# Gate bias as three bf16 rows, router inside the next tile's products, own buffers in the final pass, first gather ahead of VectorE's splits

**Profile.** One profiled execution on the slowest core, in us unless ns is written; L12 is line 12 of the kernel. 1 busy time (PEld: TensorE's weight loads), 2 busy tenths in 40 slices (PEclk: granted clock), 3 DMA queues, 4 the chain that ended last, 5 costly groups with the idle time before them and its releaser, 6 DMA issues.

```text
span 1784.9 us, 27983 instructions
## 1 busy us (share of the span) xinstructions
PE 1675.9 (94%) x11032; PEld 1511.6 (85%) x11032; DVE 1011.5 (57%) x1427; ACT 775.2 (43%) x1038; POOL 311.2 (17%) x346
## 2 busy tenths in 40 slices
PE   6999999999999999999999899699999999999980
PEld 5999988899988999989999788578888888888860
DVE  5113411167763333223564433589999899898965
ACT  6222211133333233233311122277777778787850
POOL 0000300000010112211011400013233333232310
PEclk9999999999999999999999999699999999999995
DMA  6322523212132223465843312689999999999958
GB/s 191 122 75 87 177 77 124 81 56 95 56 138 102 91 88 96 125 203 174 291 143 115 110 71 71 241 289 378 376 382 374 374 377 401 390 391 380 389 194 300
DMA packets 123930, 365.69 MB, mean 205 GB/s; under 512 B 20129, under 2 KB 80097, under 8 KB 97618
## 3 DMA queue, kind: packets, MB, share of 16 engines
q1 hardware_dynamic: 103250, 312.77, 48.3%
q0 software_dynamic: 19344, 46.99, 7.2%
q10 hardware_dynamic: 1232, 4.46, 0.6%
HBM read 330.41 MB, written 68.52 MB: 224 GB/s over the span
## 4 chain that ended last, share of the span: by engine, by line
PE 89%; DVE 5%; DMA 3%; ACT 1%; issue 1%; POOL 0%; SPq 0%; DVEq 0%; POOLq 0%; ACTq 0%
PE ps L801 15%; PE ps L803 15%; PE ps L802 15%; PE ps L1197 6%; PE ps L1199 6%; PE ps L1198 6%; PE ps L1220 3%; PE ps L1222 3%; PE ps L1221 3%; PE ps L973 2%; PE ps L948 2%; PE ps L1186 2%; DVE part L2024 1%; DMA out_y_prompt<-part 1%; PE ps L874 1%; PE ps L957 1%
## 5 line engine op out<-in xcount | busy, mean ns | idle before, releaser
L801 PE MATMUL ps<-part,part 128*128 128x256 f32 (+3 forms) x1912 | 608.9, 318 | 12.3 <-DVE part L1817 8.5
L803 PE MATMUL ps<-part,part 128*128 128x256 f32 (+3 forms) x1912 | 594.3, 311 | 0.0
L802 PE MATMUL ps<-part,part 128*128 128x256 f32 (+3 forms) x1912 | 594.1, 311 | 0.0
L2024 DVE TENSOR_TENSOR part<-part,part 128x2048 fp32r<-128x2048 f32 x192 | 438.8, 2292 | 58.5 <-ACT part L1490 54.2
L1490 ACT ACTIVATE part<-part 128x2048 fp32r<-128x2048 f32 x192 | 368.2, 1919 | 122.5 <-PE ps L1199 88.6
L801 PEld LDWEIGHTS ps<-part,part 128*128 128x128 f32 x1912 | 366.5, 192 | 21.4 <-DVE part L1817 10.4
L802 PEld LDWEIGHTS ps<-part,part 128*128 128x128 f32 x1912 | 366.9, 192 | 4.6
L803 PEld LDWEIGHTS ps<-part,part 128*128 128x128 f32 x1912 | 366.1, 191 | 5.2
L1197 PE MATMUL ps<-part,part 128*128 128x512 f32 x512 | 204.6, 400 | 5.1 <-DVE part L2030 4.0
L1199 PE MATMUL ps<-part,part 128*128 128x512 f32 x512 | 201.1, 393 | 0.0
L1198 PE MATMUL ps<-part,part 128*128 128x512 f32 x512 | 200.9, 392 | 0.0
(11 more groups left out here) (238 smaller groups left out, 1930.5 us busy)
## 6 DMA issues: line engine op xcount, KB each, us to landing
part<-w_gate SPq DMA_DIRECT2D x64, 1024.0 KB, 7.8
part<-w_up SPq DMA_DIRECT2D x64, 1024.0 KB, 7.2
part<-w_down SPq DMA_DIRECT2D x64, 1024.0 KB, 7.1
part<-w_in SPq DMA_DIRECT2D x25, 1024.0 KB, 5.5
part<-x_prompt SPq DMA_DIRECT2D x16, 512.0 KB, 3.6
part<-expert_out_scratch SPq DMA_DIRECT2D x8, 1024.0 KB, 6.8
gate_scratch<-part POOLq DMA_DIRECT2D x32, 192.0 KB, 3.1
part<-gate_scratch SPq DMA_DIRECT2D x4, 1088.0 KB, 7.5
```

Source lines behind the costliest of these rows:

```text
L801: mm(out, lhs[0](k), rhs[0](k), start=(k == 0), stop=False)
L802: mm(out, lhs[0](k), rhs[1](k), start=False, stop=False)
L803: last = mm(out, lhs[1](k), rhs[0](k), start=False, stop=(k == n - 1))
L2024: tt(elo[:, off % NSPL, :], eraw[:, off % NRAW, :], ehi[:, off % NSPL, :].bitcast(F32), ALU.subtract)\
```

**Old kernel.**

| what | value |
|---|---|
| time, median of 3 runs | 1786.44 us (1785.76 to 1787.35) |
| profiled execution: its own time | 1786.94 us |
| profiled execution: span | 1784.9 us |
| TensorE busy | 1675.9 us, 94% of the span |
| VectorE busy | 1011.5 us, 57% |
| ScalarE busy | 775.2 us, 43% |
| GpSimd busy | 311.2 us, 17% |
| chain that ended last | PE 89%, DVE 5%, DMA 3%, ACT 1% |

**Reference program.**

```python
def sgu(u, v, v_norm_g, w_s, b_s):
    ...
    vn = rmsnorm(v, v_norm_g)
    vc = vn.reshape(b, s // lc, lc, A_GROUPS, A_GROUP_DIM)
    wm = jnp.tril(w_s[:, :lc, :lc])
    f = jnp.einsum('gts,bnsgc->bntgc', wm, vc) + b_s[:, :lc].T[None, None, :, :, None]
    return u * f.reshape(b, s, A_WIDTH), vn

def branch_merge(x, a_out, b_out, ga, gb, w_proj_a, w_proj_b, w_out):
    m = jax.nn.sigmoid(ga) * (a_out @ w_proj_a) + jax.nn.sigmoid(gb) * (b_out @ w_proj_b)
    return x + m @ w_out

def channel_mix(h, norm_g, w_gr, b_gr, w_er, b_er, w_gate, w_up, w_down):
    xn = rmsnorm(h, norm_g).reshape(b * s, d)
    lg = (xn @ w_gr).astype(jnp.float32) + b_gr.astype(jnp.float32)
    grp = jnp.argmax(lg, axis=-1)
    ...
    y = grouped_experts(xn, eid.reshape(-1), wt.reshape(-1), w_gate, w_up, w_down)
    return h + y.reshape(b, s, d)
```

**Modification.** The gate bias is split once on VectorE into three bf16 rows, each the rounding of what the earlier ones leave, and the rows are put on three partitions by three small transfers. The bias product in `gate_unit` then has bf16 operands of three rows in place of float32 operands of one. The router's product of the previous tile moves from after a tile's products to before their last quarter, and VectorE takes its logits before it waits for the tile. ScalarE splits the first three weight chunks right after the output stage; VectorE starts its part only after GpSimd has issued the first gather, and takes the activations' split after two chunks instead of three. The final pass has a buffer for every tile: sums go into the input's own buffer, up to four loads run ahead, and no sum waits for a store. Some semaphores are merged.

```diff
+    bsplit = Lay(l2b.at).take(3 * AG * P // 2).bitcast(BF16)[0:1, :].rearrange("p (i g t) -> p i g t", i=3, g=AG)
     wmT = l2b.take(AG, P)
     wmS = l2b.take(AG, NSAMP)
+    bias3 = l2b.take(AG * P // 2).bitcast(BF16)[0:3, :].rearrange("p (g t) -> p g t", g=AG)
...
-    yy = [lf.take(2, D) for _ in range(3)]
-    yo = [lf.take(D) for _ in range(2)]
+    yy = [lf.take(2, D) for _ in range(TILES)]
+    yo = [y[:, 0, :] for y in yy]
+    NYG = 4
...
+            if n == 4:
+                sp.wait_ge(s("bias_split"), 1)
+                for i in range(3):
+                    dma(bias3[i:i + 1], bsplit[:, i]).then_inc(s("gate_in"), 16)
...
-            if t >= 3:
-                sp.wait_ge(s("yo_ready"), t - 2)
-            dma(yy[t % 3][0:w, :, :], y_d.rearrange("(t j) d -> t j d", j=2)[col0(t):col0(t) + w]).then_inc(s(f"yg_in{t % 3}"), 16)
+            if t >= NYG:
+                sp.wait_ge(s("yo_ready"), t - NYG + 1)
+            dma(yy[t][0:w, :, :], y_d.rearrange("(t j) d -> t j d", j=2)[col0(t):col0(t) + w]).then_inc(s(YG[t % NYG]), 16)
...
-            one = cst[0:1, CONE:CONE + P]
+            one = cbf[0:3, BONE:BONE + P]
...
-            mm(out, one, bsr[0:1, g:g + 1, :].to_broadcast([1, len(tiles), P]), start=True, stop=True)
+            mm(out, one, bias3[:, g:g + 1, :].to_broadcast([3, len(tiles), P]), start=True, stop=True)
...
-        def out_half(i, half):
-            return three(bank(2 * (i % 2) + half), [lambda k, v=v: v[i % 2][:, k, :] for v in (mh, ml)],
-                         [lambda k, v=v: v[:, k, 512 * half:512 * half + 512] for v in wo], KT)
+        def out_part(i, half, k0, k1):
+            out, cols = bank(2 * (i % 2) + half), slice(512 * half, 512 * half + 512)
+            for k in range(k0, k1):
+                mm(out, mh[i % 2][:, k, :], wo[0][:, k, cols], start=(k == 0), stop=False, skip_group_check=True)
+                mm(out, mh[i % 2][:, k, :], wo[1][:, k, cols], start=False, stop=False, skip_group_check=True)
+                last = mm(out, ml[i % 2][:, k, :], wo[0][:, k, cols], start=False, stop=(k == KT - 1), skip_group_check=True)
+            return last
...
             if i >= 1:
-                out_half(i, 0)
+                out_part(i, 0, 0, KT)
                 h_transposes(i - 1)
-                last = out_half(i, 1)
+                out_part(i, 1, 0, KT // 2)
+                router(i - 1)
+                last = out_part(i, 1, KT // 2, KT)
             last.then_inc(s("out_mm"), 1)
-            if i >= 1:
-                router(i - 1)
...
+        act.wait_ge(s("out_mm"), TILES)
+        for off in range(3):
+            c_hi(0, off, first=True)
+
...
-        act.wait_ge(s("x2_st0"), 16 * 5)
-        act.wait_ge(s("x2_st1"), 16 * 4)
-        for off in range(3):
-            c_hi(0, off, first=True)
         xg_hi(0)
...
+        def split_bias():
+            dve.wait_ge(s("gate_in"), 48)
+            for i in range(3):
+                own.then_wait(cp(bsplit[:, i], bsr[0:1, :, :])) if i < 2 else \
+                    cp(bsplit[:, i], bsr[0:1, :, :]).then_inc(s("bias_split"), 1)
+                if i < 2:
+                    own.then_wait(tt(bsr[0:1, :, :], bsr[0:1, :, :], bsplit[:, i], ALU.subtract))
...
+            elif un[0] == 1 and un[1] == 1:
+                split_bias()
...
+            if t >= 1:
+                logits(t - 1)
             dve.wait_ge(s("out_mm"), t + 1)
...
-            if t >= 1:
-                logits(t - 1)
...
-        for off in range(3):
-            c_lo(0, off)
+        dve.wait_ge(s("index_used"), 1)
+        c_lo(0, 0)
+        c_lo(0, 1)
         xg_lo(0)
+        c_lo(0, 2)
         c_lo(0, 3)
...
-            dve.wait_ge(s(f"yg_in{t % 3}"), 16 * (t // 3 + 1))
-            if t >= 2:
-                dve.wait_ge(s(f"y_out{t % 2}"), 16 * (t // 2))
+            dve.wait_ge(s(YG[t % NYG]), 16 * (t // NYG + 1))
...
+            if b == 0:
+                pool.sem_inc(s("index_used"), 1)
```

More of the change, by code:

```diff
@@ L359, in _build @@
     yb = Lay(AFTER_H).take(D)
+    YG = ("yg_in0", "yg_in1", "yg_in2", "yg_in3")
     lf = Lay(0)
-    yy = [lf.take(2, D) for _ in range(3)]
-    yo = [lf.take(D) for _ in range(2)]
+    yy = [lf.take(2, D) for _ in range(TILES)]
+    yo = [y[:, 0, :] for y in yy]
+    NYG = 4
     ps = ctx.enter_context(nc.psum_tensor("ps", [P, 8, 512], F32))
@@ L780, in _ @@
             sp.wait_ge(s(f"v_st{j}"), 16 * vst_n[-1][j])
-        sp.wait_ge(s("vn_out"), 16)
+        sp.wait_ge(s("masks_in_v_out"), 32)
         for j in range(2):
@@ L850, in _ @@
             last = tr(pair(4)[:, g, :], wsp[:, g, :], ident)
-        last.then_inc(s("ws_T"), 1)
+        last.then_inc(s("spatial_mm"), 1)
         pe.wait_ge(s("spatial_ready"), 1)
         mm(ps[0:NSAMP, 6, 0:AG * NS].rearrange("p (g t) -> p g t", t=NS), cst[0:NS, CREP:CREP + NSAMP],
-           wmT[0:NS, :, 0:NS], start=True, stop=True).then_inc(s("ws_rep"), 1)
+           wmT[0:NS, :, 0:NS], start=True, stop=True).then_inc(s("spatial_mm"), 1)
         gate_n = [0]
@@ L862, in gate_unit @@
             if m == 0:
+                pe.wait_ge(s("gate_in"), 96)
+                pe.wait_ge(s("masks_in_v_out"), 16)
                 pe.wait_ge(s("vn_ready"), TILES)
@@ L877, in gate_unit @@
                 out = ps[:, b, 0:NSAMP]
-                mm(out.rearrange("p (n t) -> p n t", t=NS), one, bsr[0:1, g:g + 1, 0:NS].to_broadcast([1, NB, NS]),
+                mm(out.rearrange("p (n t) -> p n t", t=NS), one, bias3[:, g:g + 1, 0:NS].to_broadcast([3, NB, NS]),
                    start=True, stop=True)
@@ L1478, in _ @@
                 hT_evac(t)
[L1480 to L1483, removed]
         def c_hi(b, off, first=False):
@@ L1490, in c_hi @@
             act_(ehi[:, off % NSPL, :], eraw[:, off % NRAW, :], ACT.Copy).then_inc(s("e_hi"), 1)
+        act.wait_ge(s("out_mm"), TILES)
+        for off in range(3):
+            c_hi(0, off, first=True)
+        act.wait_ge(s("rt_diff"), 1)
+        act_(R["d4"], R["d4"], ACT.Exp).then_inc(s("rt_exp"), 1)
+        act.wait_ge(s("rt_diff"), 2)
+        act_(R["ex"], R["ex"], ACT.Exp).then_inc(s("rt_exp"), 1)
         def xg_hi(b):
@@ L1556, in _ @@
             if t == ST:
-                dst, src = o["y_sample"].rearrange("b s d -> (b s) d"), yo[t % 2][0:NSAMP, :]
+                dst, src = o["y_sample"].rearrange("b s d -> (b s) d"), yo[t][0:NSAMP, :]
             else:
-                dst, src = o["y_prompt"][0, P * t:P * t + P, :], yo[t % 2]
+                dst, src = o["y_prompt"][0, P * t:P * t + P, :], yo[t]
             act.dma_start(dst, src).then_inc(s(f"y_out{t % 2}"), 16)
@@ L1665, in _ @@
                 dve.wait_ge(s("const2_in"), 32)
-                dve.wait_ge(s("masks_in"), 16)
+                dve.wait_ge(s("masks_in_v_out"), 16)
             elif kind == "u":
                 if m == 0:
-                    dve.wait_ge(s("ws_T"), 1)
+                    dve.wait_ge(s("gate_in"), 96)
+                    dve.wait_ge(s("spatial_mm"), 1)
                     tt(wmT, pair(4), cst[:, CTRIL:CTRIL + P].unsqueeze(1).to_broadcast([P, AG, P]), ALU.mult)\
                         .then_inc(s("spatial_ready"), 1)
-                    dve.wait_ge(s("ws_rep"), 1)
+                    dve.wait_ge(s("spatial_mm"), 2)
                     tt(wmS[0:NSAMP, :, :].rearrange("p g (b t) -> p g b t", t=NS),
@@ L2082, in _ @@
         for t in range(TILES):
-            dve.wait_ge(s(f"yg_in{t % 3}"), 16 * (t // 3 + 1))
-            if t >= 2:
-                dve.wait_ge(s(f"y_out{t % 2}"), 16 * (t // 2))
+            dve.wait_ge(s(YG[t % NYG]), 16 * (t // NYG + 1))
             w = NSAMP if t == ST else P
-            out, (ya, yc) = yo[t % 2][0:w, :], (yy[t % 3][0:w, j, :] for j in range(2))
+            out, (ya, yc) = yo[t][0:w, :], (yy[t][0:w, j, :] for j in range(2))
             i = TORD.index(t)
@@ L2095, in _ @@
         dma = nc.gpsimd.dma_start
-        dma(cbf[:, :], a["c_bf16"]).then_inc(s("masks_in"), 16)
+        dma(cbf[:, :], a["c_bf16"]).then_inc(s("masks_in_v_out"), 16)
         def window_store(kv, g, t, src, sm):
@@ L2117, in _ @@
         pool.wait_ge(s("vn_ready"), TILES)
-        dma(o["state_sgu_v_sample"][0].rearrange("b t c -> (b t) c"), vn[0:NSAMP, ST, :]).then_inc(s("vn_out"), 16)
+        dma(o["state_sgu_v_sample"][0].rearrange("b t c -> (b t) c"), vn[0:NSAMP, ST, :]).then_inc(s("masks_in_v_out"), 16)
         for m in range(3 * AG):
```

**Forecast.** TensorE was taken to bound the stages around the change, except the routing-to-first-expert step and the final pass, where DMA and VectorE alternate. Gate 14, router 2, activations 1 and final pass 4 sum to 21 us, 1765.5; forecast 1767 us, range 1760 to 1775.

**Outcome.** Change in run time: -1.5%.

The changed kernel took 1759.44 us (median of 4 runs, 1756.68 to 1760.03) against 1786.1 us for the kernel before (median of 4 runs): a ratio of 0.9847 with a 95% interval of 0.9832 to 0.9862, so 24.6 to 30.0 us less.

A forecast was written before the change was run, and what follows sets the result against it.

The forecast's parts named there:

- the 1 us set aside for the switches: Gate stage: 10 us from wide bias products plus 5 us from narrower ones, booked as 14 us after loss at switches.
- 37 us of transfers remain, and start and end cannot overlap: 4 us: Final pass: own buffers remove VectorE's waits of up to 5.05 us for output stores; transfers remain, so 4 us gained.
- The router's term: Tail of output stage: last router, 4.23 us idle behind queued logits, would wait only for its transposes; 2 us booked.
- the other term: Before the first expert: its activations, split last behind three weight splits, would be split earlier; about 1 us.
- The rival outcome: Gate stage keeps its length through hidden waits, and held weight splits delay experts by 3 us: 1789 us; slower 0.03.

**Why the prediction was right in direction and too small.**

**The main cause: the gate bias left TensorE's path. Right in mechanism and size.** The prediction took the gate stage to be bound by TensorE and the bias to cost one pass in place of 0.83 us, 14 us in all. The stage fell from 131.2 to 116.6 us, 14.6 us, more than half of the 26.7 us by which the kernel got faster; with the bias changed alone the kernel took 1769.49 us against 1787.61, and the stage again 116.6 us. One part was a little off: a wide bias product still takes 0.26 us and not 0.17, so the sixteen of them save 0.57 us each, 9.1 us and not 10, which the 1 us set aside for the switches covers; the narrow and sample ones save 5.1 us together as forecast. With a bias of one rounded fp32r row the stage took 120.0 us: 11.2 us come with one instruction in place of two, 3.4 us with two-byte operands. What the two extra rows cost by themselves was not measured.

**The step that failed: "37 us of transfers remain, and start and end cannot overlap: 4 us".** The final pass gave 8.1 us (50.7 to 42.6), twice the forecast, and the same 8.0 us when it was changed alone. The step took the DMA engines' busy time for a fixed amount. It was not: share times length was 0.74 x 50.7 = 37.5 us before and 0.81 x 42.6 = 34.5 us after, for the same 13.66 MB, so 3 us of the transfers' own time went. The other kernels repeat it: 37.1 to 37.5 us in the three traces whose sums wait for stores, 34.5 to 35.0 us in the five where they do not. The idle time fell from 13.2 to 8.1 us, 5.1 us, about what had been booked, and nearly all that is left of it lies at the start and the end of the pass, which the prediction had said cannot overlap. With the wait for the output stores put back alone, the pass took 50.1 us with a share of 0.74 and 272 GB/s; with three loads ahead in place of four it took 43.7 us. So the store waits had been holding the sums, the sums held the loads, and the DMA engines worked at 269 GB/s; without them the middle of the pass runs at 394 to 410 GB/s. Why the same packets keep an engine busy for less time in a fuller pass was not isolated. The Trainium skill, page "DMA: Bandwidth & Descriptors", section "Bandwidth", gives 435 GB/s as the ceiling of the ports; the 410 GB/s agree with a ceiling of that kind, and by that figure the 13.66 MB would take 31.4 us, an estimate. The same section puts the limit of HBM for each core at about 358 GB/s; the 394 to 410 GB/s measured here, with one core at work, lie above it.

**The router and the first expert: right, somewhat small.** 3 us were booked: 2 because the last router would no longer wait for the logits, and 1 for an earlier split of the first expert's activations. The stretch gave 4.2 us, 132.1 to 127.9. With the router put back alone it was 131.5 us, so some 3.6 us are the router's, and 0.6 us are left for the order of the first expert's splits. The router's term had the wait right and missed the clock. Counted from the stretch's first transpose, the last router starts 2.2 us earlier (at 107.2 us in place of 109.4). Besides, it used to start after 4.23 us of idle TensorE, ran at a granted clock of 0.50 (1.2 of 2.4 GHz) and took 3.60 us; now it starts after 1.11 us, runs at 0.94 (nearly all at 2.4 GHz) and takes 2.01 us. This second part cannot be counted on. With the store wait of the final pass put back, which acts some 600 us later, the same router after the same wait of 1.11 us took 3.50 us at a granted clock of 0.54, and the stretch 129.1 us:

```profile
1110.60 3.50 PE L1125 MATMUL ps<-part,part 128*128 128x36 f32 x16 [1.11 <-ACT part L1476]
```

In the other two traces with the moved router (three loads ahead, and the fp32r bias) it took 1.97 and 1.98 us. The Trainium skill, page "TensorE: Matmul & The Clock Gate", section "Part 1: The HAM clock gate", describes such a gate, whose setting follows how busy the array has been; the rows agree that the clock falls behind idle time, but what made it fall in that one trace stays open. Of the other term: the gather took 4.4 us from its start to the first transposes before and 4.2 us now, and the activations, which queued 0.62 us behind the third weight split, now wait 0.04 us.

**What came back.** The experts took 1.0 us more: the last one 1.6 us more, the others together 0.6 us less. A hand-over between engines leaves TensorE idle in the last expert, for 1.88 us in both kernels, and behind it the granted clock sometimes falls. Windows behind that gap, in the kernel before:

```profile
1730.00:1732.00 2.00, 2.00 (x11) 1.65 (x10) 0.00 (x0) 0.00 (x0) 0.00 (x0) 1.00 0.37 144
```

and in the changed kernel:

```profile
1709.30:1711.30 2.00, 2.00 (x6) 1.58 (x5) 0.00 (x0) 0.00 (x0) 0.00 (x0) 0.50 0.37 144
```

Six products in 2 us in place of eleven; ScalarE waited 8.18 us for the last products and not 6.57, the 1.6 us. The clock also fell with the final pass changed alone, with the router back and with the fp32r bias, and stayed at 1.00 with the gate bias alone, with the store wait back and with three loads ahead. So it fell in just the four kernels that have the final pass of the change as it is, although that pass runs only behind this gap. With one trace of each kernel that may be chance; the cause stays open.

**The rival outcome.** The prediction's way to be slower was that the gate stage hid a wait for VectorE or the weights, and that holding the splits for the gather would delay the experts. Neither happened: the gate stage shrank by what the bias products shrank, and the splits' stretch got shorter.

The sum of 21 us was 14 + 3 + 4; measured were 14.6 + 4.2 + 8.1 - 1.0, and 1.3 us of scatter in stretches that the change does not touch. So 4.1 of the 6.2 us that the sum was short lie in the final pass. The forecast of 1767 us was set 1.5 us above its own sum, which took it further off.

**What to carry to other kernels.**

Look at the instruction count of a small float32 product before calling it small: a bias row of float32 on a bound TensorE cost 0.83 us where three bf16 rows cost 0.26 us. Where DMA alternates with a light engine, do not take the DMA engines' busy time in a pass with gaps for a fixed amount: estimate the transfers at the rate that full stretches show elsewhere in the trace. In the kernel before, the slices of its page that lie in the experts move 374 to 401 GB/s, which would give 34.1 to 36.5 us for these 13.66 MB, an estimate; 34.5 us were measured. Take the wait for stores out of the sums' way: a buffer for every tile makes that possible, but with the buffers there and the wait left in, the pass still took 50.1 us. Judge small terms by stretches between events of the trace: the three that the change touched repeated within 0.1 to 1.2 us where their code was the same, while the long ones scattered by up to 2.5 us and the runs of one kernel by 3 to 5 us.

**What the runs showed that was not expected.**

The busy time of the DMA engines for the same 13.66 MB fell from 37.5 to 34.5 us when the gaps were taken out. A weight load of 128 columns takes 90 ns in bf16 with three rows and 181 ns in fp32r with one; with 128 rows the medians are 96 to 100 ns in bf16 and 188 to 192 ns in four-byte types, so the type sets most of it and the rows little. An idle gap of 1.88 us before the last expert's last products cost nothing or 1.6 us, by whether the granted clock stayed at 1.00 or fell to 0.50 behind it; and the last router, after the same 1.11 us of idle time, took 1.97 to 2.01 us in three traces and 3.50 us in a fourth.
